# Attention scores: the causal tables of four banks laid down ahead of the score matmuls

### What is the reference?

```
sc = jnp.einsum('bhmqd,bhmkd->bhmqk', qb, kt).astype(jnp.float32)
qpos = q0 + jnp.arange(Q_BLOCK)
sc = jnp.where(kpos[None, :] <= qpos[:, None], sc, -jnp.inf)
p = jax.nn.softmax(sc, axis=-1)
a = p[:, :, 0] - lam * p[:, :, 1]
```

### What does the change do?

Each bank now gets one table matmul for both of its maps, with the table read twice through a repeated dimension, so that it has twice the columns. All four tables come first. Then follow the eight score matmuls in the same order as before, map 0 to 3 of the first half and then of the second, with no other matmul between them. The accumulation of a bank ends with its second map.

```diff
+                causal = causal_b[:, SEQ - width:].rearrange("p (a n) -> p a n", a=1).broadcast_to((P, 2, width))
+                for j in range(4):
+                    nc.tensor.matmul(tiles(bank[j][:, 0:2 * width], 2), ident_b[:], causal, start=True, stop=False)
                 for t in range(2):
                     for j in range(4):
-                        to = bank[j][:, t * width:(t + 1) * width]
-                        nc.tensor.matmul(to, ident_b[:], causal_b[:, SEQ - width:], start=True, stop=False)
-                        last = nc.tensor.matmul(to, z[Q_G][32 * j:32 * j + 32, t, q * P:(q + 1) * P],
-                                                z[K_G][32 * j:32 * j + 32, t, 0:width], start=False, stop=True)
+                        last = nc.tensor.matmul(bank[j][:, t * width:(t + 1) * width], z[Q_G][32 * j:32 * j + 32, t, q * P:(q + 1) * P],
+                                                z[K_G][32 * j:32 * j + 32, t, 0:width], start=False, stop=(t == 1))
                 last.then_inc(scores_psum, 1)
```

### What does the profiler show before the change?

One profiled execution on the slowest core, in us unless ns is written; L12 is line 12 of the kernel. 1 busy time (PEld: TensorE's weight loads), 2 busy tenths in 40 slices (PEclk: granted clock), 3 DMA queues, 4 the chain that ended last, 5 costly groups with the idle time before them and its releaser, 6 DMA issues.

```text
span 1492.9 us, 21166 instructions
## 1 busy us (share of the span) xinstructions
PE 1435.6 (96%) x7337; PEld 1203.0 (81%) x7337; DVE 1214.9 (81%) x1296; ACT 957.5 (64%) x1066; POOL 116.3 (8%) x90
## 2 busy tenths in 40 slices
PE   6898999999997999999999999999999999999996
PEld 6776999989775788788888878878888887887884
DVE  6977444467887998898799899889879989988997
ACT  5234433434344777877778777787777877768774
POOL 1542000002451000000000000000000000000000
PEclk9889999999797999999999999999999999999998
DMA  9623655545325999899899989979979999998992
GB/s 310 228 93 106 201 177 194 187 152 174 108 92 192 322 379 367 308 377 376 306 366 379 334 307 379 380 265 378 377 276 368 373 354 317 388 373 294 379 382 87
DMA packets 201187, 425.64 MB, mean 285 GB/s; under 512 B 7846, under 2 KB 49466, under 8 KB 201146
## 3 DMA queue, kind: packets, MB, share of 16 engines
q1 hardware_dynamic: 199594, 420.64, 78.8%
q10 hardware_dynamic: 1296, 4.33, 0.9%
q0 software_dynamic: 256, 0.13, 0.0%
HBM read 424.02 MB, written 1.05 MB: 285 GB/s over the span
## 4 chain that ended last, share of the span: by engine, by line
PE 90%; DVE 6%; POOL 2%; ACT 1%; issue 1%; DMA 1%; POOLq 0%; DVEq 0%; SPq 0%
PE bank L1182 27%; PE bank L1184 27%; PE bank L1183 27%; PE bank L1418 2%; PE bank L1465 2%; PE bank L1455 2%; DVE work L841 1%; PE bank L1234 1%; POOL work L505 1%; DVE w_lo L777 1%; DVE stats L812 1%; DMA raw<-in_w_in_dram 1%; DVE xs L824 0%; DVE xs L818 0%; POOL work L508 0%
## 5 line engine op out<-in xcount | busy, mean ns | idle before, releaser
L788 DVE TENSOR_TENSOR w_lo<-raw,w_hi 128x1024 fp32r<-128x1024 f32 x676 | 783.5, 1223 | 45.6 <-ACT w_hi L586 45.1
L586 ACT ACTIVATE w_hi<-raw 128x1024 fp32r<-128x1024 f32 x678 | 682.3, 1060 | 82.4 <-PE bank L1184 80.2
L1182 PE MATMUL bank<-w_hi,a_hi 128*128 128x512 f32 (+1 forms) x992 | 392.5, 396 | 0.2 <-DVE a_lo L804 0.2
L1184 PE MATMUL bank<-w_hi,a_lo 128*128 128x512 f32 (+1 forms) x992 | 383.7, 387 | 0.0
L1183 PE MATMUL bank<-w_lo,a_hi 128*128 128x512 f32 (+1 forms) x992 | 383.2, 386 | 0.0
L1182 PEld LDWEIGHTS bank<-w_hi,a_hi 128*128 128x128 f32 x992 | 186.8, 188 | 38.1 <-issue 1.9
L1183 PEld LDWEIGHTS bank<-w_lo,a_hi 128*128 128x128 f32 x992 | 186.9, 188 | 37.9 <-issue 1.9
L1184 PEld LDWEIGHTS bank<-w_hi,a_lo 128*128 128x128 f32 x992 | 186.5, 188 | 38.4
L1182 PE MATMUL bank<-w_hi,h_hi 128*128 128x512 f32 x536 | 210.3, 392 | 0.0
L1184 PE MATMUL bank<-w_hi,h_lo 128*128 128x512 f32 x536 | 208.8, 390 | 0.0
L1183 PE MATMUL bank<-w_lo,h_hi 128*128 128x512 f32 x536 | 208.7, 389 | 0.0
(11 more groups left out here) (188 smaller groups left out, 1033.9 us busy)
## 6 DMA issues: line engine op xcount, KB each, us to landing
raw<-in_moe_wg_dram SPq DMA_DIRECT2D x114, 1024.0 KB, 6.9
raw<-in_moe_wu_dram SPq DMA_DIRECT2D x113, 1024.0 KB, 7.2
raw<-in_moe_wd_dram SPq DMA_DIRECT2D x109, 1024.0 KB, 6.8
raw<-in_w_in_dram SPq DMA_DIRECT2D x18, 1024.0 KB, 6.1
raw<-in_ffn_wg_dram SPq DMA_DIRECT2D x11, 1024.0 KB, 5.2
raw<-in_ffn_wu_dram SPq DMA_DIRECT2D x11, 1024.0 KB, 5.4
raw<-in_ffn_wd_dram SPq DMA_DIRECT2D x11, 1024.0 KB, 4.9
raw<-in_w_o_dram SPq DMA_DIRECT2D x8, 1024.0 KB, 8.5
```

The lines of the kernel that those rows point to most:

```text
L586: nc.scalar.activation(w_hi[:, n % SPLIT_SLOTS, part], raw[:, n % RAW_SLOTS, part], ACT.Copy).then_inc(w_hi_ready, 1)
L788: nc.vector.tensor_tensor(w_lo[:, slot, part], raw[:, n % RAW_SLOTS, part], w_hi[:, slot, part].bitcast(F32), ALU.subtract).then_inc(w_lo_ ...
L1182: nc.tensor.matmul(target, s_hi, m_hi, start=first, stop=False)
L1184: return nc.tensor.matmul(target, s_lo, m_hi, start=False, stop=last)
```

### How fast was the old version?

| | |
|---|---|
| median of three runs | 1496.2 us (1496.04 to 1497.59) |
| span of the profiled execution | 1492.9 us |
| TensorE busy | 1435.6 us (96%) |
| TensorE weight loads | 1203.0 us (81%) |
| VectorE busy | 1214.9 us (81%) |
| ScalarE busy | 957.5 us (64%) |
| GpSimd busy | 116.3 us (8%) |
| matmul time of the tables, 32 of them | 229/286/397 ns least, median, most |
| of the scores, 64 records | 270/478/791 ns |

### Faster or slower?

New time over old: 0.992, so faster.

| | before | after |
|---|---|---|
| median of four runs | 1496.12 us | 1483.08 us |
| range | 1494.39 to 1497.59 | 1482.0 to 1483.39 |
| ratio, 95% interval | | 0.992 (0.9908 to 0.9932) |
| span of the profiled execution | 1492.9 us | 1480.0 us |
| second score stage, layer 0 and layer 1 | 9.49 and 9.95 us | 3.38 and 3.85 us |

A forecast was written before the change was run, and what follows sets the result against it. The prediction took TensorE to bound the kernel around the change. Second stages saving about 3.7 us twice and layer 0's first stage 2 us made about 9.5 us together: 1487 us, range 1483 to 1495.

The forecast's parts named there:

- TensorE bounds the kernel in the second score stage of each layer: Second score stages: the chain runs only through TensorE's matmuls, 9.49 and 9.95 us; VectorE waits 4.8 us in layer 0.
- Only the second pass of one score matmul runs beside the first of the next, 9 pass times instead of 16, so a stage takes 6 us and saves 3.7: Second score stages: about 9 pass times of 0.31 to 0.58 us instead of 16, saving about 3.7 us twice.
- Four wide tables cost 2.2 us instead of 2.6: Table matmuls of a score stage: four of 512 columns cost 2.2 us instead of eight at 0.33, 2.6 us.
- Layer 0's first stage pays 2 us, layer 1's nothing: First score stages: layer 0 has 2 us open after its exponentials; in layer 1 VectorE's 9.42 us of taps hide it.
- Nothing behind takes the gain back: After the score stages: the about 9.5 us stay saved, as the later chain is TensorE and one started by its projections.
- The way to slower: no overlap, and a clock that stays low in the projection behind the stage: Projection after a score stage: 48 products partly at 0.21 instead of 0.12 us, about 3 us a stage, 1500 us; slower 0.04.

### Why was the prediction right in direction and range, and where its sum was off?

The change makes the kernel 13.0 us faster (1496.12 to 1483.08 us; forecast 1487, range 1483 to 1495, so the time lies only just inside it). The main cause is that TensorE now runs the score matmuls of four row groups, which use 32 rows of the array each, at the same time: the 16 passes of a second stage (two for each float32 matmul) take 2.09 us, where two of them alone took up to 1.15 us; in the kernel before, a causal-table matmul of full height ahead of each kept them apart. With a full-height matmul of only 16 columns put back ahead of each score matmul the kernel took 1496.32 us, as before the change; with one of the same columns but 32 rows high it took 1483.8 us. The Trainium skill, "TensorEngine Tiling (Array Packing)", Key Properties, says that tiles operate independently and that changing the tiling mode drains TensorE. Both runs agree with it.

- *TensorE bounds the kernel in the second score stage of each layer.* Right. These took 9.49 and 9.95 us, and VectorE waited 9.5 us there in both layers together. Cut to 3.38 and 3.85 us, they brought 12.2 us together, and by the two traces layer 1 alone moved from 7.0 to 13.1 us ahead across its second stage.
- *Only the second pass of one score matmul runs beside the first of the next, 9 pass times instead of 16, so a stage takes 6 us and saves 3.7.* Right that passes overlap, wrong in how far, and this is the largest miss: 16 passes took 2.09 us, at the low clock of 0.50 in layer 1, with four under way at a time. A stage took 3.38 and 3.85 us, and the saving was 6.1 us in each layer. The reason behind the term, that neighbours in the program overlap, was wrong as well: with the two maps of one row group one behind the other the kernel took 1482.5 us and the passes 2.04 and 2.11 us in the two layers. The eight score matmuls took 8 x 1.15 = 9.2 us at the low clock one at a time and 2.09 us together, which is 4.4 times; it is more than four, as the two passes of a matmul started 0.59 us apart before, while the last three of the four sets of four start 0.43 us apart (at 386.88, 387.31 and 387.73 us). The Trainium skill, "TensorE: Matmul & The Clock Gate", Measured speedup vs the span model, gives 3.07 times for four matmuls of 32 rows and 512 columns. The same page of the Trainium skill, "The mechanism", says that matmuls start and end strictly in program order. With a group's four passes in a block four passes still ran from the first moment, and their starts lay 13 ns apart, against 7 ns with the groups in turn: the distance doubles with the number of passes that a group has before the next one comes, so each of the four is most likely of another group. For these passes the measurement speaks against program order.
- *Four wide tables cost 2.2 us instead of 2.6.* They took 1.86 us at the low clock of layer 1, so the size was nearly right, but not because there are four: eight narrow tables laid down first took the same 1.86 us, and the kernel 1482.3 us. Where the tables stand matters, their number does not.
- *Layer 0's first stage pays 2 us, layer 1's nothing.* Layer 1's did pay nothing, since VectorE's taps follow it. Layer 0's let the second stage begin 1.8 us earlier, as forecast, but this doesn't reach the end: with the change in the second stages alone the kernel took 1482.4 us.
- *Nothing behind takes the gain back.* Wrong. TensorE reached the pooling matmul early, stood still for 2.3 us, and the output product behind it ran at a mean granted clock of 0.71 for 9.09 us, where it had taken 6.60 us at 1.00. In layer 1 it took 8.18 us at 0.80 instead of 6.58 at 1.00. With the first stages left as they were, layer 0's product took 6.60 us again: TensorE began it 2.1 us later (at 100.11 instead of 98.04 us) and was through 0.4 us earlier (106.71 instead of 107.13 us). That is where the first stage's 2 us went in these traces. Part of the loss is made up further on: layer 1 begins 7.0 us earlier, not 5.0, and about 1 us of that is four matmuls of the convolution module's variance in layer 0 that took 2.09 us before and take 1.14 us now.
- *The way to slower: no overlap, and a clock that stays low in the projection behind the stage.* It didn't come about: the passes overlap, and the clock did not stay low in the projection behind the score stage, which ran at a granted clock of 0.96 in layer 0 (75.35 to 82.5 us) and 0.88 in layer 1 (388.4 to 394.8 us). Before, it was 0.76 and 0.80 (83.24 to 90.65 and 401.41 to 408.5 us).

The sum: forecast 3.7 + 3.7 + 2, about 9.5 us. By the runs, 6.1 + 6.1 from the second stages and nothing measurable from the first, 12.2 us, against 13.0 measured; the rest is within the spread of the runs of the kernel before (3.2 us). The two misses pulled opposite ways, 4.8 us too little for the overlap and 2 us too much for the first stage, and it is luck that the time lies inside the range: with the first stage's 2 us on top, 14.2 us would have come off, 1481.9 us, below the range.

Left open: how TensorE picks the passes of the four groups when the program gives them in blocks. The trace names the operands of these matmuls alike, so that the four at work belong to four groups is read from the distance of their starts, and no run looked at how far ahead TensorE can reach. The full-height small matmul and the 32-row one also differ in the flag that begins a sum, and no run changed that alone. Whether each group needs a bank of its own was not tried. The Trainium skill, "TensorEngine Tiling (Array Packing)", Gotcha 1: PSUM Pressure, says that different row tiles can't access one bank at the same time; no run here shows it. Why the clock fell in the output product stays open too. The pause ahead of it does not tell: with a pause of 1.5 us it ran at 1.00 in the kernel before and at 0.67 with the full-height small matmuls, and with the change in the second stages alone it ran at 1.00 behind 0.7 us in layer 0 and at 0.79 behind 0.8 us in layer 1.

### What carries over to other kernels?

Matmuls that use only 32 rows should stand together, with no full-height matmul between them; here each row group also had a bank of its own. One of only 16 columns ahead of each of them cost the whole gain. Lay such full-height work, here a mask, down first and accumulate onto it. Then look at what the next engine does with the time: only the stages where TensorE ended the wait paid here, and 2 us of an earlier arrival were lost again in a product that ran at a lower clock.

### What was not expected of the hardware?

- Sixteen float32 passes of 32 rows by 256 columns took 2.09 us at a granted clock of 0.50, and 2.04 and 2.11 us in the two layers with the groups' passes in blocks: the order of the passes in the program made no difference.
- One full-height matmul of 16 columns ahead of each of eight score matmuls puts a stage from 3.9 back to 7.8 us (layer 1), although each one's own share is 0.1 us.
- The score stage with these full-height small matmuls in it ran at a higher granted clock than before (0.87 against 0.63 in layer 1), with the same score passes, and the output product 23 us after it at a lower one (0.68 against 1.00), although the pause ahead of it was 1.5 us in both. A saving of 2.1 us in the stage was lost there entirely.
